# Adaptive-norm modulation in a hybrid attention block: second half summed on VectorE for shift and scale together, hi tiles on VectorE, normalisation on ScalarE

## What was changed

The second half's shift is no longer made by matmuls: VectorE sums shift and scale columns together, 1024 wide, and TensorE sums both over the partitions. `hi` tiles move to VectorE for every step of chunks 1 to 3 and for steps 4 to 7 of chunk 0, and to ScalarE for steps 0 to 3. Normalisation of chunks 1 to 3 moves to ScalarE: chunk 1 in one go after step 7 of chunk 0, the others one tile per step in steps 3 to 6. The lo part of weight block 0 moves from VectorE to GpSimd. VectorE's list is interleaved anew around these.

```diff
         def norm_on_dve(ch, j):
-            return ch > 0 or j < TPC // 2
+            return ch == 0 and j < TPC // 2
...
-        def shift_row(half):
-            return k_t[0:1, half * CH:(half + 1) * CH]
-
-        def scale_sum(half):
-            return k_t[:, (2 + half) * CH:(3 + half) * CH]
+        shift_row, scale_sum, both_sum = k_t[0:1, 0:CH], k_t[:, CH:2 * CH], k_t[:, 2 * CH:4 * CH]
...
-            return k < KT // 2 if ch == 0 else k in (0, 2, 6)
+            return ch > 0 or k >= KT // 2
...
-            return b % 2 == 0 or b == 1
+            return b > 0 and (b % 2 == 0 or b == 1)
...
-            sp.wait_ge(ada_rows, 2)
+            sp.wait_ge(ada_rows, 1)
             sp.wait_ge(ada_acc, 2 * KT)
...
+            split_lo(0)
             for t in range(NC * KT):
                 if not lo_on_dve(t):
                     split_h(t)
...
             inverse_deviation(0)
-            normalize(0)
-            for half in range(2):
-                act.wait_ge(ada_rows, half + 1)
-                act.activation(shift_row(half), misc[half][0:1, :], ACT.Copy).then_inc(ada_copied, 1)
-                if half == 0:
-                    split_hi(0)
-                act.wait_ge(mod_ready, 2 * (half + 1))
-                if half == 0:
-                    for k in range(KT // 2):
-                        modulate(k)
+            normalize(0, range(TPC))
+            act.wait_ge(ada_rows, 1)
+            act.activation(shift_row, misc[0][0:1, :], ACT.Copy).then_inc(ada_copied, 1)
+            split_hi(0)
+            act.wait_ge(mod_ready, 2)
+            for t in range(NC * KT):
+                ch, k = divmod(t, KT)
+                if t == KT // 2:
                     act.wait_ge(lam_ready, 2)
                     act.activation(lam_sum[:, :], lam_sum[:, :], ACT.Exp).then_inc(lam_ready, 1)
-            for t in range(KT // 2, NC * KT):
-                ch, k = divmod(t, KT)
+                    act.wait_ge(mod_ready, 4)
                 modulate(t)
                 if not hi_on_dve(t):
                     top(t)
                 if ch == 0 and k == KT - 2:
                     inverse_deviation(1)
+                if ch == 0 and k == KT - 1:
+                    normalize(1, range(TPC))
                 if ch and k == 2:
                     if ch + 1 < NC:
                         inverse_deviation(ch + 1)
                     take_k(0, ch - 1)
                     take_z(ch - 1)
+                if ch and ch + 1 < NC and 3 <= k < 3 + TPC:
+                    normalize(ch + 1, range(k - 3, k - 2))
...
-                total, src = scale_sum(half), w_ada_sb[:, half, k, 1, :]
+                total = both_sum if half else scale_sum
+                src = w_ada_sb[:, 1, k].rearrange("p s n -> p (s n)") if half else w_ada_sb[:, 0, k, 1, :]
...
             modulation(0)
-            split_w_lo(0)
-            lambda_products()
             for k in range(KT // 2):
-                split_h(k)
                 sum_scale(KT + 2 * k)
                 sum_scale(KT + 2 * k + 1)
+                split_h(k)
+                if k == 0:
+                    lambda_products()
             lambdas()
             half_stats(1, 0)
             half_stats(1, 1)
             modulation(1)
-            for n in range(2, 2 * TPC):
-                half_stats(1, n)
-            statistics(1)
-            deviation(1)
+            for k in range(KT // 2, KT):
+                if k < KT - 1:
+                    half_stats(1, 2 * (k - 3))
+                    half_stats(1, 2 * (k - 3) + 1)
+                else:
+                    statistics(1)
+                    deviation(1)
+                split_h(k)
             normalize(1)
...
-            shift_step(KT)
             modulation_columns(0)
...
-                    if ch == 0 and k < KT // 2:
-                        shift_step(KT + 1 + 2 * k)
-                        if k < KT // 2 - 1:
-                            shift_step(KT + 2 + 2 * k)
```

More of the change, by code:

```diff
@@ L725, in inverse_rms, with normalize @@
                 act.activation(rms_inv, rms_inv, ACT.Exp, scale=-0.5).then_inc(rms_ready, 1)
-            def normalize(ch):
+            def normalize(ch, tiles):
                 act.wait_ge(norm_ready, ch + 1)
-                for j in range(TPC):
+                for j in tiles:
                     if norm_on_dve(ch, j):
@@ L1313, in shift_step @@
             def shift_step(n):
-                half, k = divmod(n, KT)
                 pe.wait_ge(ada_in[n], 16)
-                ins = pe.matmul(misc[half][0:1, :], silu_c[:, k:k + 1], w_ada_sb[:, half, k, 0, :], start=(k == 0), stop=(k == KT - 1))
-                if k == KT - 1:
+                ins = pe.matmul(misc[0][0:1, :], silu_c[:, n:n + 1], w_ada_sb[:, 0, n, 0, :], start=(n == 0), stop=(n == KT - 1))
+                if n == KT - 1:
                     ins.then_inc(ada_rows, 1)
@@ L1325, in modulation_columns @@
                 pe.wait_ge(ada_acc, KT * (half + 1))
[L1326 to L1332, removed]
+                sums_of = [(KT, scale_sum)] if half == 0 else [(0, both_sum[:, 0:CH]), (KT, both_sum[:, CH:2 * CH])]
+                for base, total in sums_of:
+                    for j in range(TPC):
+                        at = base + half * TPC + j
+                        ins = pe.matmul(po[:, at:at + 1], total[:, j * P:(j + 1) * P], ones[:, 0:1], start=True, stop=True)
+                if half == 0:
+                    pe.wait_ge(ada_copied, 1)
+                    for j in range(TPC):
+                        ins = pe.transpose(po[:, j:j + 1], shift_row[:, j * P:(j + 1) * P], ones[0:1, 0:1])
                 ins.then_inc(ada_cols, 1)
```

## The computation

```python
shift, scale, gate = jnp.split(jax.nn.silu(c) @ w_ada + b_ada, 3, axis=-1)
h    = _layernorm(x) * (1.0 + scale[:, None]) + shift[:, None]     # x: 1 x 2048 x 1024
proj = h @ w_in                                                    # q, k, v, gate of two head groups, forget logits
ya   = diff_attention(...) * silu(gate_A);  yb = forgetting_attention(...) * silu(gate_B)
x    = _layernorm_affine(ALPHA * x + gate[:, None] * (concat(ya, yb) @ w_out), ln_g, ln_b)
```

## Where the time went without the edit

| | |
|---|---|
| median of 3 runs | 725.94 us (725.04 to 727.09) |
| profiled execution, its own time | 725.08 us |
| its span on the slowest core | 723.3 us |
| spans of the eight cores | 717.0 to 723.3 us |
| busy: PE, DVE, ACT, POOL | 93%, 59%, 35%, 30% |
| PE busy in 30 to 40, 60 to 70, 110 to 120 us | 6.18, 5.91, 7.65 of 10 us |
| granted TensorE clock in the same stretches | 0.75, 0.66, 0.68 of full |

### Profiler output for the unedited kernel

One profiled execution on the slowest core, in us unless ns is written; L12 is line 12 of the kernel. 1 busy time (PEld: TensorE's weight loads), 2 busy tenths in 40 slices (PEclk: granted clock), 3 DMA queues, 4 the chain that ended last, 5 costly groups with the idle time before them and its releaser, 6 DMA issues.

```text
span 723.3 us, 10009 instructions; the slowest of 8 cores (717.0 to 723.3 us)
## 1 busy us (share of the span) xinstructions
PE 671.5 (93%) x3592; PEld 562.3 (78%) x3592; DVE 427.6 (59%) x936; ACT 251.7 (35%) x551; POOL 219.5 (30%) x303
## 2 busy tenths in 40 slices
PE   1696998999999999999999999999999999999793
PEld 0144676888988898889888988898889888988672
DVE  4468944556355635563657375836383638389977
ACT  1215773232324232423242334333333333347401
POOL 0004673041413131313131313231323132314842
PEclk9987998999999999999999999999999999999997
DMA  7995001000000000000000000000000000037131
GB/s 242 333 319 169 1 1 58 30 30 30 31 29 30 30 30 30 29 31 30 30 30 29 30 30 30 30 29 30 30 30 30 30 30 30 30 113 266 60 146 58
DMA packets 19778, 47.12 MB, mean 65 GB/s; under 512 B 1808, under 2 KB 6160, under 8 KB 19728
## 3 DMA queue, kind: packets, MB, share of 16 engines
q1 hardware_dynamic: 19728, 46.47, 19.4%
HBM read 45.42 MB, written 1.05 MB: 64 GB/s over the span
## 4 chain that ended last, share of the span: by engine, by line
PE 83%; DVE 6%; issue 4%; DMA 3%; ACT 2%; SPq 2%; POOL 1%; DVEq 0%; POOLq 0%; ACTq 0%
PE proj L1377 17%; PE proj L1379 17%; PE proj L1378 17%; PE st L1452 10%; PE po L1490 9%; DMA w_ada_sb<-in_w_ada 3%; PE misc L1475 2%; PE misc L1317 1%; PE st L1307 1%; POOL h_lo L567 1%; PE misc L1460 1%; PE po L1495 1%; SPq L486 1%; PE proj L1413 1%; ACT h_hi L658 1%
## 5 line engine op out<-in xcount | busy, mean ns | idle before, releaser
L1377 PE MATMUL proj<-h_hi,w_hi 128*128 128x512 f32 (+1 forms) x608 | 252.5, 415 | 0.0
L1379 PE MATMUL proj<-h_hi,w_lo 128*128 128x512 f32 (+1 forms) x608 | 225.4, 371 | 0.0
L1378 PE MATMUL proj<-h_lo,w_hi 128*128 128x512 f32 (+1 forms) x608 | 224.8, 370 | 0.0
L1379 PEld LDWEIGHTS proj<-h_hi,w_lo 128*128 128x128 f32 x608 | 115.0, 189 | 19.7
L1378 PEld LDWEIGHTS proj<-h_lo,w_hi 128*128 128x128 f32 x608 | 115.9, 191 | 13.4
L1377 PEld LDWEIGHTS proj<-h_hi,w_hi 128*128 128x128 f32 x608 | 115.7, 190 | 13.7 <-issue 0.2
L592 POOL TENSOR_TENSOR sums<-scores 128x256 f32<-128x256 f32 x15 | 11.1, 737 | 368.6 <-ACT scores L718 368.6
L599 POOL TENSOR_TENSOR sums<-scores,sums 128x224 f32<-128x224 f32 (+6 forms) x210 | 105.4, 502 | 23.6 <-POOL sums L599 0.4
L1452 PE MATMUL st<-q_pad,k_t 128*128 128x64 f32 (+7 forms) x512 | 93.0, 304 | 0.8 <-ACT q_pad L679 0.6
L1452 PEld LDWEIGHTS st<-q_pad,k_t 128*128 128x128 f32 x512 | 82.8, 190 | 12.0 <-ACT q_pad L679 0.7
L1120 DVE TENSOR_TENSOR scores<-scores,misc 128x512 f32<-128x512 f32 (+3 forms) x120 | 45.7, 449 | 62.5 <-PE misc L1469 62.5
(11 more groups left out here) (216 smaller groups left out, 838.9 us busy)
## 6 DMA issues: line engine op xcount, KB each, us to landing
w_raw<-in_w_blocks SPq DMA_DIRECT2D x32, 512.0 KB, 3.3
w_ada_sb<-in_w_ada SPq DMA_DIRECT2D x16, 512.0 KB, 17.0
early_hi<-in_x SPq DMA_DIRECT2D x8, 512.0 KB, 14.1
w_raw<-in_w_gate SPq DMA_DIRECT2D x8, 512.0 KB, 4.1
late_lo<-in_x SPq DMA_DIRECT2D x4, 512.0 KB, 9.2
late_lo<-in_w_out SPq DMA_DIRECT2D x4, 512.0 KB, 5.7
late_hi<-in_w_out SPq DMA_DIRECT2D x4, 512.0 KB, 7.0
y_t<-in_x SPq DMA_DIRECT2D x2, 512.0 KB, 19.7
```

Source lines behind the costliest of these rows:

```text
L1377: pe.matmul(out_ap, w_hi[:, b % 2, k, :], hi, start=(k == 0), stop=False)
L1378: pe.matmul(out_ap, w_hi[:, b % 2, k, :], lo, start=False, stop=False)
L1379: ins = pe.matmul(out_ap, w_lo[:, b % 2, k, :], hi, start=False, stop=(k == KT - 1))
```

## Expected

The change was taken to act only between 29 and 120 us, with TensorE bound by its own matmuls afterwards; -1.7 us at the start plus 2.7 us in chunks 1 and 2 gave +1.0 on 725.9, so 727.0 us, range 723.3 to 730.0.

## Timing with the edit

Change in run time: +0.70%.

| | before | changed |
|---|---|---|
| median | 726.09 us (4 runs) | 731.56 us (4 runs) |
| profiled execution, its own time | 725.08 us | 731.07 us |
| span of its slowest core | 723.3 us (core 2) | 729.2 us (core 7) |

The ratio is 1.0070, 95% interval 1.0054 to 1.0086. The change made the kernel slower by 5.5 us. The same changed kernel, measured again later beside new runs of the kernel before, gave 1.0057 (1.0023 to 1.0092), so the size is uncertain by some 2 us and the sign is not.

What follows compares the result with a forecast made beforehand.

Steps and rivals of the forecast that it cites:

- ScalarE's wait: Chunks 1 and 2, after the fourth modulated tile: ScalarE waits for VectorE's hi and five small operations, about 3 us.
- The gain of 1.7 us at the start: Start, up to chunk 1's transposes: these begin near 62.5 instead of 64.1 us, counted as 1.7 us gained.
- The second modulation: Start, after projection step 3 and sixteen column products: near 49 us instead of 53.6.
- double sums: Start, second half: eight vector sums of 1024 columns at 1.3 us each, ending near 44 us.
- The wait for the ninth weight piece: Start: the first modulation no longer waits for the w_ada piece landing at 31.26 us, saving about 2.6 us.
- Chunk 1's transposes: TensorE at the start of chunk 1: they begin near 62.5 instead of 64.1 us.
- The lump of four normalisations on VectorE: Chunks 1 and 2: 5.99 us holding back hi of step 6, costing TensorE some 1.7 and 0.9 us, goes.
- About 2.7 us later in all by chunk 3: Chunks 1 and 2: net loss from ScalarE waiting and normalising 1.2 us more in each of four steps, 2.7 us.
- the next chunk's transposes: Chunks 1 and 2, step 5: they come late because ScalarE waits and then normalises; part of the 2.7 us loss.
- The stall at the end of chunk 3: End of chunk 3: the old stall is kept unchanged; no size given.
- The strongest way to faster: Chunks 1 and 2: ScalarE runs ahead, its wait is hidden, both stalls vanish, near 722 us; faster overall given 0.27.

## Afterwards

### Why the prediction was wrong

The forecast was 727.0 us, +1.0, as a gain of 1.7 us at the start less a loss of 2.7 us in chunks 1 and 2. Measured were 731.6 us and, in a second measurement, 729.6 us.

**The main cause.** The changed order makes ScalarE wait for VectorE in the middle of each of chunks 1 and 2. ScalarE modulates the tile of step 3, VectorE makes hi from it and then the deviation of the next chunk, and only then can ScalarE normalise. It sat idle 2.86 and 2.84 us there. The modulation of step 4 stands behind the wait and the first normalisation in ScalarE's list, so TensorE ran out of work in that step. Moving the deviation one step ahead of that hand-over, with all the work left as it was, brought the kernel from 731.6 to 722.9 us, 0.35% faster than the kernel before. ScalarE's wait fell to 0.50 us, and on TensorE step 4 came 2.0 us behind step 3 instead of 4.0 or more.

**The gain of 1.7 us at the start: right in sum, not in each part.** The second modulation was forecast near 49 us and came at 46.7. Seven of the eight double sums took 1.28 us each, forecast 1.3. The wait for the ninth weight piece, put at 2.6 us, gave 1.8: in the median core the first modulation started at 30.0 us for 31.8. Chunk 1's transposes were forecast 1.6 us earlier and came 2.1 us earlier in the median core. With only the new start (second half summed 1024 wide, hi of chunk 0, chunk 1 normalised on ScalarE) the kernel took 723.74 us against 725.43 us, 1.7 us less, with an interval of 0.9 to 2.8. That the figure is met to a tenth is partly luck.

**The lump of four normalisations on VectorE, said to cost TensorE 1.7 and 0.9 us, goes: right.** In the kernel before, step 6 of chunk 1 came 3.3 us behind step 5 on TensorE and step 6 of chunk 2 2.3 us, where an undisturbed step takes 1.6. In the changed kernel, on a core without a clock fall, both come 1.6 us behind. So 1.7 and 0.7 us went.

**ScalarE's wait: right in kind and length.** About 3 us were forecast, 2.86 and 2.84 measured.

**"About 2.7 us later in all by chunk 3": mis-sized, and here the forecast failed.** With only the new order of chunks 1 to 3 put into the kernel before (their hi tiles on VectorE, chunks 2 and 3 normalised on ScalarE), the kernel took 730.19 us against 725.43 us, so the term is 4.8 us. Two things were wrong in it:

- The stalls. The loss was looked for in the next chunk's transposes, needed in step 5. The larger stall comes one step earlier, at the tile that ScalarE modulates behind its wait. On a core of the changed kernel without any clock fall, step 4 came 2.4 us late in chunk 1 and 2.6 us late in chunk 2, and step 5 came 1.3 us late in each. Less what the kernel before lost in the same chunks (0.7 and 1.7 us, then 0.5 and 0.7), that is 4.0 us: more than the forecast's 2.7 before any fall of the clock.
- TensorE's clock. The forecast has no term for it. From the end of chunk 0 to the end of chunk 3 the kernel before took 45.7 us on a core without a clock fall. In the two traces of the changed kernel the two cores without a fall took 49.7 us, the other fourteen 50.3 to 54.1. On core 3 the mean clock was 0.66 between 94 and 104 us, where the same core had 1.00 before; it fell 1.0 us behind the start of a step that had come 4.20 us behind the one before it. The Trainium skill, "TensorE: Matmul & The Clock Gate", section "HAM oscillation — how this bites in real kernels", describes the kind: a wait between groups of matmuls lets the clock be lowered, and the work that follows starts at the lower level. The trace of core 3 agrees in kind. But on core 0 the same step came 4.18 us behind the one before it, and the clock did not fall.

The stall at the end of chunk 3, said to stay, did stay: step 6 came 3.8 us behind step 5 on every core before and after. The slowest core of the trace before, from which the forecast was read, had a clock fall at it (16.5 us for chunk 3, the seven others 14.7 to 14.8). In the changed kernel six of eight cores had one (15.3 us or more). A core that pays for the fall in both kernels shows less of the loss than one that pays only after the change.

**A part that no reading of the change could give.** In the first profile of the changed kernel four cores ran several stretches of 4 to 5 us at a clock of 0.81, which cost its slowest core about 3 us. In the trace of the second measurement there were none, and the time was 729.6 us. Three figures for the change without these stretches lie close together: +3.4 us in the second measurement, +2.5 us when 3 us are taken off the first (an estimate), and +3.1 us as the sum of its two parts measured alone (4.8 less 1.7). All are above the forecast of +1.0. Why the stretches came was not tested. The 729.6 us lie inside the forecast's range, 731.6 us outside.

**"The strongest way to faster", 722 us, if ScalarE's wait were hidden,** had the mechanism right. ScalarE did not run far enough ahead for that, but hiding the wait by order gave 722.85 us. One stall stayed even then: step 5, ahead of which the next chunk's transposes stand, still came 2.9 us behind step 4.

Chunk 3 took 15.5 us in the median core with the earlier deviation and 14.8 before. The stall there is the same (3.8 us between the starts of steps 5 and 6); the clock fell at it on seven of eight cores instead of one. Why it falls on more cores in one run than in another stays open.

### What to carry to other kernels

When work moves from one engine to another, write down the order in which the two now hand over, and look for a hand-over and back within one step. Then look at what stands behind the wait in the waiting engine's list: here it was the next tile, and that cost more than the transposes one would think of first. The moved normalisations themselves cost nothing that could be measured (722.85 us with them on ScalarE and the deviation early, 723.74 us with those of chunks 2 and 3 left on VectorE). The order did: putting the producer one step earlier was worth 7 to 8 us (0.35% faster than the kernel before, against 0.57% and 0.70% slower). So try the producer of a small scalar, such as a deviation, ahead of the large operation that stands beside it. And lay an estimate against the median core as well as the slowest one: a stall's price on TensorE is its length plus the clock that may fall behind it, and which cores it falls on differs from run to run.

### What the runs showed of the hardware

- A granted clock of 0.81 in stretches of 4 to 5 us (the mean between 193 and 198 us was 0.83), while TensorE was busy without a break and had 1.00 on both sides. In one execution of the changed kernel cores 4 to 7 had five or six of them, the first five 73 us apart, and one more of 8.3 to 8.5 us near 665 us; cores 0 to 3 had none. In the trace of the kernel before six cores had one, near 660 us, for 7.6 to 13.4 us. The Trainium skill, "TensorE: Matmul & The Clock Gate", section "Seeing it yourself", names a current limiter that takes a whole die to 13/16 = 0.81 and holds it while dense matmuls last. The level agrees, and in the changed kernel so do the four cores. In the kernel before the six were cores 0 to 5. The holding does not agree: each of the short stretches ended with TensorE as busy as before, and a second trace of the changed kernel had none at all.
- A VectorE operation on 4 columns took 1.28 us in one place and 0.16 us in another. It was slow where it began while GpSimd's `h_lo` ran. Over all eight cores of all six traces, 112 of the two kinds of three-operand operation in the chain did so: they took 1.1 to 1.3 us and ended 0.02 us behind that `h_lo`. The other 416 took 0.16 us. In a chain of dependent small operations that is the largest term, and it is in the kernel before, the changed one and the one with the earlier deviation (1.28, 1.28, 1.19 us).
- The same stall lowers TensorE's clock on one core and not on another. In the changed kernel a first matmul came 4.18 us behind that of the step before on core 0 and 4.20 us on core 3; of the two the clock fell on core 3 alone. A stall that was the same on all cores of six traces (3.77 or 3.78 us between the starts of two steps) had a fall on one core of eight in the kernel before and on seven of eight with the earlier deviation.
